# Two layer ends of a hybrid diffusion step: expert rows turned by products with weight diagonals, square sums with ones stationary

## The edit

The weights become ten 128 x 128 diagonals (wdiag), written by ScalarE. The turning of a tile is now, for each of eight groups, two products that accumulate in PSUM: the gathered rows stationary, the diagonal moving. The scaling and adding on ScalarE, VectorE and GpSimd go, and so do the filler products after steps 1 to 4. For layer 1's norm the square sums have ones stationary and the squares moving, so that each sum comes out on all partitions; the root and the reciprocal are 640 columns wide, and the diagonal and the spreading product go. The norm then reads rsb in SBUF in place of PSUM. Layer 0's own norm keeps the old way.

```diff
+        wdiag = [arena[:, o:o + 640].rearrange("p (t n) -> p t n", t=TILES) for o in (11264, 15360)]
...
                 for k in range(KC):
-                    ins = pe.matmul(bank(4)[:, tile:tile + 1], sqt[:, tile % 2, k, :], ones[:, 0:1], start=k == 0,
+                    ins = pe.matmul(pr(2)[:, tile * P:(tile + 1) * P], ones[:, :], sqt[:, tile % 2, k, :], start=k == 0,
                                     stop=k == KC - 1)
...
             for l in range(LAYERS):
-                if l:
-                    spread(l, 0)
...
-                    pe.wait_ge(*(comb_ready(l, tile + 1) if tile < 2 else comb_pool(l, tile - 1)))
+                    pe.wait_ge(*cg_in[tile](l, 32))
...
+                    if tile == 0:
+                        pe.wait_ge(*wd_ready(l, 1))
                     for k in range(KC):
-                        ins = pe.transpose(PS[:, tile % 2, k * P:(k + 1) * P], ybuf[tile % 2][:, k * P:(k + 1) * P],
-                                           ident[:, :])
+                        for ch, rows in enumerate((cga, cgb)):
+                            ins = pe.matmul(PS[:, tile % 2, k * P:(k + 1) * P], rows[:, tile, k * P:(k + 1) * P],
+                                            wdiag[ch][:, tile, :], start=ch == 0, stop=ch == 1)
...
-                    if step < TILES:
-                        if step:
-                            idle(3, 2 * ((step - 1) % 2))
-                        else:
-                            idle(6)
+                    if step == 0:
+                        idle(6)
...
                 if l == 0:
                     act.wait_ge(*sq_ready(0, TILES))
+                    act.activation(stat[:, 0, 0:TILES], stat[:, 2, 0:TILES], ACT.Sqrt,
+                                   bias=epsc[:, :], scale=1.0 / D).then_inc(std_ready.sem, 1)
                 else:
                     act.wait_ge(*sq_used(l, TILES + KC * n))
-                act.activation(stat[:, 0, 0:TILES], bank(4, TILES) if l else stat[:, 2, 0:TILES], ACT.Sqrt,
-                               bias=epsc[:, :], scale=1.0 / D).then_inc(std_ready.sem, 1)
+                    act.activation(rsb[:, :], pr(2), ACT.Sqrt, bias=epsc[:, :], scale=1.0 / D).then_inc(std_ready.sem, 1)
...
                 rows_back(p * 2 + 4, 0, p + 2)
+                for tile in range(TILES):
+                    for ch in range(2):
+                        ins = act.mul(wdiag[ch][:, tile, :], ident[:, :], rcol[:, 5 + ch, tile:tile + 1])
+                ins.then_inc(wd_ready.sem, 1)
                 act.activation(stat[:, 2, 15:16], epsc[:, :], ACT.Sqrt)
...
-                    if step < TILES:
-                        act.wait_ge(*cg_in[step](l, 32))
-                        if step >= 2:
-                            act.mul(cgb[:, step, :], cgb[:, step, :], rcol[:, 6, step:step + 1])
-                        act.mul(cga[:, step, :], cga[:, step, :], rcol[:, 5, step:step + 1]).then_inc(ca_ready.sem, 1)
...
-                for tile in range(2, TILES):
-                    pool.wait_ge(*ca_ready(l, tile + 1))
-                    pool.wait_ge(*yt_done(l, tile - 1))
-                    pool.tensor_tensor(ybuf[tile % 2], cgb[:, tile, :], cga[:, tile, :], ALU.add).then_inc(comb_pool.sem, 1)
...
                 dve.wait_ge(*std_ready(l, 1))
+                if l:
+                    dve.reciprocal(rsb[:, :], rsb[:, :]).then_inc(dg_ready.sem, 1)
+                    dve.drain()
+                    return
...
+                by = rsb if l else pr(2)
...
                         ins = dve.scalar_tensor_tensor(out=tmp4[:, k % 4, a:b], in0=xT[:, k, a:b], scalar=gs[:, 0, k, s:s + 1],
-                                                       in1=pr(2)[:, a:b], op0=ALU.mult, op1=ALU.mult)
+                                                       in1=by[:, a:b], op0=ALU.mult, op1=ALU.mult)
...
-                def combined(tile):
-
-                    dve.wait_ge(*ca_ready(l, tile + 1))
-                    dve.scalar_tensor_tensor(out=ybuf[tile % 2], in0=cgb[:, tile, :], scalar=rcol[:, 6, tile:tile + 1],
-                                             in1=cga[:, tile, :], op0=ALU.mult, op1=ALU.add).then_inc(comb_ready.sem, 1)
...
-                for step in range(TILES + 2):
-                    if step < 2:
-                        combined(step)
-                    if 0 <= step - 1 < TILES:
-                        added(step - 1)
-                    if l + 1 < LAYERS and step == 4:
+                for step in range(TILES + 1):
+                    if step < TILES:
+                        added(step)
+                    if l + 1 < LAYERS and step == 3:
                         modulation(l + 1, 0)
-                    if l + 1 == LAYERS and 0 <= step - 2 < TILES:
-                        final_rows(step - 2)
+                    if l + 1 == LAYERS and step:
+                        final_rows(step - 1)
```

More of the change, by code:

```diff
@@ L432, in build @@
         first_in = Signal(cg_in[0].sem, 48)
-        ca_ready = sig("ca_ready", TILES)
-        comb_ready = sig("comb_ready", 2)
-        comb_pool = sig("comb_pool", TILES - 2)
+        wd_ready = sig("wd_ready", 1)
         yt_done = sig("yt_done", TILES)
@@ L640, in late_load @@
             def late_load(l):
-                sp.wait_ge(*rn_done(l, 1))
+                sp.wait_ge(*(dg_ready(l, 1) if l else rn_done(0, 1)))
                 for n in range(PRE, PRE + 5):
@@ L2054, in norm @@
             def norm(l, ks):
-                if ks[0] == 0:
-                    dve.wait_ge(*rn_done(l, 1))
+                if ks[0] == 0 and l == 0:
+                    dve.wait_ge(*rn_done(0, 1))
+                by = rsb if l else pr(2)
                 def scaled(k):
```

## The program it belongs to

```python
def hier_moe(h, lp):
    ...
    tv, ti = lax.top_k(le_sel, TOP_K)                  # TOP_K = 2
    tw = jax.nn.softmax(tv, axis=-1) * gw
    ...
    act = jax.nn.silu(gate) * up * dense_w[..., None].astype(h.dtype)
    return jnp.einsum('bsef,efd->bsd', act, lp['moe_w2'])

def trunk_layer(x, cond, lp, layer, ctx):
    ...
    h = rms_norm(x, lp['norm1_g']) * (1 + scale1) + shift1
    y, own = mixers(h, lp, layer, ctx)
    x = x + gate1 * y
    h2 = rms_norm(x, lp['norm2_g']) * (1 + scale2) + shift2
    x = x + gate2 * hier_moe(h2, lp)
    return x, own
```

## Where the time went without the edit

| | us |
|---|---|
| median of 3 runs | 1787.7 |
| lowest, highest | 1785.29, 1788.49 |
| the profiled execution's own time | 1786.96 |
| its span in the profile | 1785.1 |
| PE busy | 1632.4 (91%) |
| DVE busy | 1172.5 (66%) |
| ACT busy | 891.5 (50%) |
| POOL busy | 475.7 (27%) |

### Its profile

The page is one execution under the profiler, slowest core; times in us unless marked ns, Lnnn a source line. Parts: engine busy times, 40 slices in busy tenths (PEclk is TensorE's granted clock), DMA queues, the critical chain, the costliest instruction groups (busy, mean ns, idle before and its releaser), DMA issues.

```text
span 1785.1 us, 33890 instructions
## 1 busy us (share of the span) xinstructions
PE 1632.4 (91%) x13289; PEld 1103.4 (62%) x13289; DVE 1172.5 (66%) x1877; ACT 891.5 (50%) x1477; POOL 475.7 (27%) x434
## 2 busy tenths in 40 slices
PE   5899989999999996999889999899999899879995
PEld 3478766777765565544466886677776655645444
DVE  4495354777734847988566916477774385589974
ACT  4322555666642122878543236366665411358874
POOL 0223243112232212223143315321122411222213
PEclk8899999999999998999989999999999999999998
DMA  9565435532235554999945542232223275389975
GB/s 328 184 213 180 156 133 198 192 122 78 65 119 203 186 204 173 383 404 407 333 164 168 189 167 94 77 105 78 75 78 105 100 266 219 118 302 404 405 307 195
DMA packets 191627, 351.49 MB, mean 197 GB/s; under 512 B 15795, under 2 KB 99314, under 8 KB 191218
## 3 DMA queue, kind: packets, MB, share of 16 engines
q1 hardware_dynamic: 182005, 320.17, 50.6%
q0 software_dynamic: 7776, 28.32, 4.3%
q10 hardware_dynamic: 1693, 0.89, 0.2%
HBM read 288.32 MB, written 61.01 MB: 196 GB/s over the span
## 4 chain that ended last, share of the span: by engine, by line
PE 66%; DVE 11%; DMA 8%; ACT 6%; issue 5%; DVEq 2%; SPq 1%; ACTq 1%; POOL 1%; POOLq 0%
PE PS L445 39%; PE PS L452 12%; PE PS L1193 3%; PE PS L1177 3%; DMA arena<-in_moe_w 3%; DMA y_rows<-scratch 3%; PE PS L963 2%; DVE arena L2591 2%; PE PS L928 1%; PE PS L945 1%; DMA arena<-in_c_wukv 1%; SPq L783 1%; ACT arena L1617 1%; PE PS L995 1%; DMA hpart<-h_rows,wulo 1%
## 5 line engine op out<-in xcount | busy, mean ns | idle before, releaser
L1909 POOL TENSOR_TENSOR wlo<-wf,whi 128x256 f16<-128x256 f32 (+1 forms) x276 | 294.1, 1099 | 850.5 <-ACT whi L1533 800.0
L445 PE MATMUL PS<-hpart,whi 128*128 128x320 f16 x2048 | 423.7, 300 | 19.0 <-ACT arena L1617 17.8
L445 PE MATMUL PS<-hpart,wlo 128*128 128x320 f16 x1024 | 306.7, 299 | 0.0
L445 PE MATMUL PS<-whi,hpart 128*128 128x256 f16 (+2 forms) x1536 | 285.0, 286 | 11.2 <-DVE hpart L2790 7.3
L445 PEld LDWEIGHTS PS<-hpart,whi 128*128 128x128 f16 x2048 | 190.2, 98 | 108.8 <-issue 39.8
L445 PE MATMUL PS<-wlo,hpart 128*128 128x256 f16 (+2 forms) x768 | 217.8, 286 | 0.0
L445 PEld LDWEIGHTS PS<-whi,hpart 128*128 128x128 f16 x1536 | 148.0, 98 | 65.8 <-issue 26.9
L2397 DVE TENSOR_REDUCE stat<-PS 128x1 f32<-128x640 f32 (+1 forms) x160 | 110.6, 712 | 80.2 <-PE PS L1177 77.6
L1617 ACT ACTIVATE arena<-PS,pcol 128x320 f32<-128x320 f32 x128 | 67.5, 527 | 167.9 <-PE PS L445 162.8
L452 PE MATMUL PS<-hpart,whi 128*128 128x128 f16 (+1 forms) x768 | 139.5, 305 | 12.4 <-DVE hpart L2072 10.8
L2225 DVE SCALAR_TENSOR_TENSOR scratch<-scratch,cw 128x655 f32<-128x655 f32 x120 | 138.8, 1198 | 4.8 <-issue 0.4
(11 more groups left out here) (368 smaller groups left out, 2851.5 us busy)
## 6 DMA issues: line engine op xcount, KB each, us to landing
arena<-in_moe_w SPq DMA_DIRECT2D x68, 1024.0 KB, 13.7
arena<-in_w_ada SPq DMA_DIRECT2D x48, 1024.0 KB, 7.9
wf<-in_w_gate SPq DMA_DIRECT2D x32, 1024.0 KB, 6.0
wf<-in_moe_w SPq DMA_DIRECT2D x28, 1024.0 KB, 13.2
g_rows<-arena SPq DMA_DIRECT2D x128, 160.0 KB, 1.8
wf<-in_w_in SPq DMA_DIRECT2D x18, 1024.0 KB, 9.5
y_rows<-scratch SPq DMA_DIRECT2D x34, 512.0 KB, 12.1
arena<-g_rows SPq DMA_DIRECT2D x24, 640.0 KB, 5.0
```

Of the source, the lines that this page charges most:

```text
L445: ins = pe.matmul(out, st, mv, start=first and n == 0, stop=last and n == 2)
L1909: ins = pool.tensor_tensor(lo[:, a:b], wf[j][:, a:b], hi[:, a:b], ALU.subtract)
```

## Timing with the edit

Run time went up by 0.68%.

With the change the kernel takes 1799.7 us (median of five runs, 1797.2 to 1802.8) against 1788.0 us before (five runs, 1785.3 to 1789.9). The ratio is 1.0068, with a 95% interval of 1.0051 to 1.0085. The profiled execution took 1797.36 us, its span is 1795.5 us, 10.4 us over the span before. That is one of the shorter executions: the two longest, 1802.67 and 1802.79 us, had a mean granted TensorE clock of 0.974 of full speed, the two shortest, 1797.19 and 1797.36 us, 0.98. So the traces account for 10.4 us, and the medians lie 11.8 us apart.

A forecast was written before the change was run, and what follows sets the result against it. TensorE was taken to pace layer 0's end; layer 1's end waits for gathered rows, then ScalarE, GpSimd and TensorE in turn. 1787.7 + 8 + 5 = 1800.7 us, set at 1800 us for some absorption; range 1793 to 1806.

The forecast's parts named there:

- two steps of the sum: At layer 0's end: ten filler products stay at 7.25 us; the 2.50 us spreading product goes, against wider root and reciprocal.
- The price of a product: Turning a tile on TensorE: from 8 transposes, 1.04 us, to 16 products of two records, 32 x 0.115 = 3.7 us.
- the strongest way to the other side: A product costs one pass, 0.13 us, a turn 2.1 us; TensorE's periods do not grow, 1785 us; chance of faster 0.06.
- Square sums at the same cost: Square sums on TensorE: weight loads are the limit, so 128 columns cost the same as one, 0.115 us a record.
- Layer 0's middle: Five tiles' turning at layer 0's end adds 2.7 + 3 x 1.5 + 2.7 = 9.9 us, about 2 us hidden behind VectorE's modulation.
- Diagonals ahead of the copy: At layer 0's end ScalarE makes ten diagonals, some 0.25 us each, before a copy TensorE waits for: 2.5 us late.
- The end of layer 0: After layer 0's tiles, the spreading product, 2.50 us, goes, against wider root and reciprocal; layer 0's end nets 8 us.
- Layer 1's end: First turn: 2.5 us gained, 4 lost; three periods lose 0.8 to 0.9 each, last turn 2.7; clock returns 1; net 5 us.

## Looking back

### Why the prediction was right

The main cause of the loss is that a tile is turned by 32 records on TensorE, 3.57 us, where eight transposes took 0.87 us, at two places where TensorE was the pace or became it. With the turning changed alone and the square sums left as they were, the kernel took 1797.8 us against 1787.4 us, ratio 1.0061 (1.0042 to 1.0081), nearly all of the change's 1.0068. With the square sums changed alone it took 1787.8 us, ratio 0.9997. The mechanism was foreseen; two steps of the sum missed, its terms for layer 1's end were added up wrongly, and that the total came within 0.3 us of the measured median is luck, as told below.

- **The price of a product.** The price of a turn of 32 matmul records (a float32 product has two, a transpose one) was worked out as two records of 0.115 us, 3.7 us a turn, from filler products and old square sums in the trace before. It measured 3.57 us; the strongest way to the other side, one record a product and 2.1 us a turn, did not come. The Trainium skill, page "TensorE: Matmul & The Clock Gate", section "Terms", says that the transpose mode is four times faster for FP32. Here a transpose went through in 0.87 / 8 = 0.109 us and an ordinary product in 3.57 / 16 = 0.223 us, a factor of two, and for this kernel the measurement decides. Each record has a weight load of its own here, and no run shows the two kinds of product without it.
- **Square sums at the same cost.** The old sums took as long for a record with one column as fillers promised for one with 128, and the prediction put that down to their weight loads. It held: 1.95 us with 128 columns against 1.84 us with one, the 16 weight loads busy for 1.87 and 1.86 us.
- **Layer 0's middle.** Foreseen were 9.9 us less 2 us hidden behind the modulation; from the first turn to VectorE's last adding of a turned tile to xT it became 7.5 us longer. A tile's period on TensorE rose from 3.96 to 5.36 us.
- **Diagonals ahead of the copy.** ScalarE writes the ten diagonals ahead of a copy that TensorE waits for. This was foreseen as 2.5 us late on TensorE; they took 3.03 us, and with them made after the copies the first turn came 3.8 us sooner and the kernel took 1796.5 us. In the changed kernel itself the first turn was only 0.9 us later than before, because the ten filler products ahead of it ran in 4.56 us at the full clock and not in 7.25 us, mostly at the lower one. The price of the diagonals was right, but the prediction took the fillers as unchanged at 7.25 us, and that step missed, by 2.7 us.
- **The end of layer 0.** The other step that missed is the spreading product going "against wider root and reciprocal", taken as a gain of some 2.4 us (what is left of 2.5 + 9.9 - 2 to make 8). The 640-column reciprocal took 4.15 us, and from the last sum to the norm it became 1.1 us longer. What made up for it was the last square sum, 2.06 us at the full clock against 3.22 us before, mostly at the lower. That gain is not the new form's: with the turning changed alone the old sum took 2.10 us. From the last adding to the norm nothing was gained. The Trainium skill, page "VectorE: DVE Perf Modes", section "First, the fixed hardware budget", says that the reciprocal is an iterative division with a repeat count of 8; no run shows the iterations, but the trace shows a long instruction, 4.15 us for 640 columns where a multiplication of that shape took 0.83 us, a factor of 5.
- **Layer 1's end.** Foreseen 5 us, measured 3.7 us: 2.7 us gained since no combining stands before the first turn, and 2.1, 2.0 and 2.3 us lost in the first turn, the three periods and the last turn. The direction of each was right. The first turn grew by 3.75 us (5.51 against 1.76 us up to the fillers behind it), where 4 us were foreseen; but the "about 6 us" at the lower clock behind that does not come out of the row of the trace that it named, eight transposes in 1.97 us, which gives 4 x 1.97 = 7.9 us for 32 records: the clock rose within the turn. The fillers behind it gave back 1.6 us (2.60 against 4.22 us) where 1 us was foreseen. The three periods, 2.0 us against 2.4 to 2.7 foreseen, and the last turn to the end, 2.3 against 2.7, were somewhat oversized. The prediction's own terms, -2.5 + 4 + 3 x 0.8 to 0.9 + 2.7 - 1, add up to 5.6 to 5.9 us and not to its 5. That the products pace this end is shown by leaving out one of the two per group there: the stretch fell by 4.8 us, to 1.1 us less than before the change, and the kernel to 1795.4 us.

In sum 8 us and 5 us were foreseen; in the traces 8.3 us and 3.7 us came, with 1.6 us less outside the two ends, where nothing was changed. That 1.6 us is within the scatter between executions: over six traced kernels the stretch up to layer 0's end spans 1.3 us and the one between the two ends 2.2 us. The 8 us of layer 0's end hides two misses that cancel: 1.6 us less before the first turn than foreseen, because of the fillers' clock, and 2.4 us more behind the last adding, where the gain did not come. Layer 1's end was 1.3 us short of the forecast, and the traces lie 10.4 us apart where the medians lie 11.8 us apart. That the range held follows from the mechanism, which carried some 10 us; the last microsecond is luck.

### What to carry to other kernels

Folding a scaling and an adding of other engines into TensorE products saved nothing at layer 0's end, where TensorE was the pace, and at layer 1's end 2.7 us of waiting, less than the products cost. Price the new records against the transposes that they replace, from rows of the same shape and type, before counting what the other engines are spared. Filler products hide part of such a cost, since they can be taken out against it (1.4 us a tile here), but not all. A kernel with the old turning and without these fillers was not run, so what they cost before is open. A reciprocal over all columns in place of a narrow one and a spreading product made the stretch to the norm 1.1 us longer in the traces, 5.1 against 4.0 us; in the time of the whole kernel the square sums changed alone showed no difference, so it is worth counting, not more.

### What the runs showed of the hardware

- A float32 reciprocal on VectorE took 4.15 us for 640 columns, 6.5 ns a column; five columns took 0.19 us.
- TensorE's clock differed over whole stretches between kernels that differ little ahead of them. The same ten filler products took 7.25 us before the change, 4.56 us with it, with the turning changed alone and with the diagonals later, and 5.98 us with the square sums changed alone. Each figure is from one execution. Busy times and granted clock of the changed kernel in two stretches at layer 0's end:

```profile
885.00:890.00 5.00, 4.89 (x24) 2.37 (x24) 0.00 (x0) 1.85 (x2) 3.78 (x5) 0.50 0.62 184
890.00:893.00 3.00, 2.29 (x16) 1.68 (x13) 0.00 (x0) 0.59 (x1) 2.39 (x3) 0.83 0.91 307
```

and of the kernel before (the columns are the stretch, its length, the busy time and instructions of PE, PEld, DVE, ACT and POOL, the granted clock, the DMA share and GB/s):

```profile
885.00:890.00 5.00, 4.32 (x21) 2.43 (x14) 0.00 (x0) 0.59 (x1) 3.78 (x5) 0.50 0.74 220
890.00:893.00 3.00, 3.00 (x8) 2.36 (x7) 0.83 (x1) 1.15 (x1) 2.16 (x3) 0.50 0.87 298
```

Both are at the lower level (0.50, 1.2 GHz) from 885 to 890 us. The changed kernel, whose TensorE had waited 4.16 us before 885.11, is back at the full clock for most of the second stretch (0.83); the kernel before, with a wait of 1.23 us before 883.04 us, stays low through it. But the length of that wait alone does not decide it. With the diagonals later the wait is 1.23 us again, and the clock fell and was back all the same before the fillers (a line of the timeline, then two stretches as above):

```profile
882.96 1.05 PE L944 MATMUL PS<-csel,rsb 128*128 128x2 f32 x8 [1.23 <-ACT rsb L1504]
...
884.00:886.00 2.00, 2.00 (x13) 0.54 (x16) 0.00 (x0) 0.71 (x1) 1.39 (x2) 0.52 0.04 12
...
888.00:893.00 5.00, 4.80 (x26) 4.36 (x27) 0.00 (x0) 3.09 (x11) 3.76 (x4) 1.00 0.92 300
```

What moves the rise was not settled.
